# Moving latent pieces, gate products and the turning of v in the order of an RWKV stage

## The diff under test

The latent pieces are dealt out anew: group 0 takes tiles 0 to 4 (before 0 to 3), group 1 takes tile 5 alone (before 4 and 5). Tile 4 is cut into four single products, each between `cross` and `grow` of one of group 0's levels. In groups 1 to 3 the two halves of a tile stand behind `root` and behind `factors`, where before they stood behind `rows` and behind `decay` (and two halves of group 1 around `grow` of level 4). The gate product leaves `bonus` and goes ahead of `cross` 2, as a part of its own; v is turned behind the latent halves (in group 0 behind `factors`), and no longer in `turned`. While tile 4 is open, its bank is skipped in the rotation.

```
--- before.py
+++ after.py
@@ -149,7 +149,8 @@
 SHARED = {"abT": ("f", 0), "ab": ("g", 0), "ak": ("s", 0), "br": ("s", 256), "kr": ("t", 0)}
 
 
-LATENT = {0: (0, 1, 2, 3), 1: (4, 5), 2: (6,), 3: (7,)}
+LATENT = {0: (0, 1, 2, 3, 4), 1: (5,), 2: (6,), 3: (7,)}
+ONE_BY_ONE = (4,)
 WITH_LATENT = {6: 5, 7: 6}
 
 
@@ -157,27 +158,29 @@
 
     for m in LATENT[c]:
         last = WITH_LATENT.get(m, 4)
-        yield "latent", m, (0, 1)
-        yield "latent", m, tuple(range(2, last))
+        if m in ONE_BY_ONE:
+            for k in range(last):
+                yield "latent", m, (k,)
+        else:
+            yield "latent", m, (0, 1)
+            yield "latent", m, tuple(range(2, last))
 
 
 def rwkv_prepare(c):
 
     piece, land = latent_pieces(c), iter(LATENT[c])
-    parts = ["rows", "latent", "decay", "latent", "mix", "root", "factors", "landed", "late", "first", "second", "masks",
-             ("cross", 2), "others", ("grow", 2), "hats", "bonus", "turned", "keyed"]
+    parts = ["rows", "decay", "mix", "root", "latent", "factors", "latent", "value", "landed", "late", "first", "second", "masks",
+             "gate", ("cross", 2), "others", ("grow", 2), "hats", "bonus", "turned", "keyed"]
     if c == 0:
         parts = ["rows", "decay", "latent", "latent", "mix", "latent", "latent", "root", "landed", "latent", "latent", "factors", "landed",
-                 "late", "first", "second", "landed", "masks", ("cross", 2), "others", ("grow", 2), "hats", "bonus", "turned",
+                 "value", "late", "first", "second", "landed", "masks", "gate", ("cross", 2), "others", ("grow", 2), "hats", "bonus", "turned",
                  "latent", "latent", "keyed"]
     for lev in LEVELS[1:]:
-        parts += [("cross", lev), ("grow", lev)]
+        parts += [("cross", lev)] + ["latent"] * (c == 0) + [("grow", lev)]
         if lev == 4 and c == 0:
             parts += ["landed"]
-        if lev == 4 and c == 1:
-            parts[-1:] = ["latent", ("grow", 4), "latent"]
-        if lev == 8 and c == 1:
-            parts[-1:] = ["landed", ("grow", 8)]
+        if lev == 32 and c == 0:
+            parts += ["landed"]
     for part in parts + ["read"]:
         if part == "latent":
             yield next(piece)
@@ -256,9 +259,9 @@
     if part == "latent":
         return [f"wp{c}"] if n[0] == 0 else []
     blocks = [f"b{x}{c}_{hh}" for x in "fgst" for hh in range(2)]
-    return {"rows": [f"ru{c}", f"ra{c}"], "decay": [f"rkk{c}"], "bonus": [f"rb{c}", f"rg{c}"], "late": [],
+    return {"rows": [f"ru{c}", f"ra{c}"], "decay": [f"rkk{c}"], "bonus": [f"rb{c}"], "gate": [f"rg{c}"], "value": [f"rt{c}_v"], "late": [],
             "mix": [], "root": [], "factors": [], "hats": [], "masks": [], "others": [], "landed": [],
-            "turned": [f"rt{c}_{x}" for x in "vbka"], "first": blocks[0:4], "second": blocks[4:],
+            "turned": [f"rt{c}_{x}" for x in "bka"], "first": blocks[0:4], "second": blocks[4:],
             "keyed": [f"rwk{c}"], "cross": [f"ix{c}_{n}"], "grow": [f"iy{c}_{n}"] + ([f"iz{c}_{n}"] if n != 32 else []),
             "read": [f"rta{c}_{pp}" for pp in range(2)] + [f"riv{c}"],
             "step": ([f"cu{c}_{n}"] if n else []) + [f"cy{c}_{n}"] + ([f"cs{c}_{n}"] if n < NCH - 1 else []), "state": [],
@@ -328,8 +331,23 @@
 HALF_BANKS, VALUE_BANK, SCORE_BANKS = (2, 3), 0, (4, 5, 1, 7, 6)
 
 
+KEPT_JOB, KEPT_UNTIL = "wp4", "ru1"
+
+
 def job_banks(sec, names):
 
+    if sec == "A":
+        banks, at, kept = [], 0, None
+        for name in names:
+            if name == KEPT_UNTIL:
+                kept = None
+            if at == kept:
+                at = (at + 1) % BANKS["A"]
+            banks.append(at)
+            if name == KEPT_JOB:
+                kept = at
+            at = (at + 1) % BANKS["A"]
+        return banks
     if sec != "L":
         return [n % BANKS[sec] for n in range(len(names))]
     first, behind = names.index("ds0_0_0"), names.index("rs0_0")
@@ -924,14 +942,16 @@
                 pe.e.wait_ge(*pe.emptied(f"rb{c}"))
                 pe.e.wait_ge(*pe.nth("rkr", c + 1))
                 mm(bank_of(f"rb{c}")[:, :], cc("blk64"), W["YB"], start=True, stop=True).then_inc(pe.fills(f"rb{c}"), 1)
+            elif part == "gate":
                 pe.e.wait_ge(*pe.emptied(f"rg{c}"))
                 if c == 0:
                     pe.e.wait_ge(*pe.nth("gl_in", 1))
                 mm(bank_of(f"rg{c}")[:, :], par(w1, W1, "g2", c * P, P), RAW[:, 13, 1:513], start=True, stop=True).then_inc(pe.fills(f"rg{c}"), 1)
             elif part == "latent":
                 latent_half(pe, c, n)
+            elif part == "value":
+                turn_feature(pe, c, "v", RAW[:, 8 + c, 1:513])
             elif part == "turned":
-                turn_feature(pe, c, "v", RAW[:, 8 + c, 1:513])
                 pe.e.wait_ge(*pe.nth("hats", c + 1))
                 for x, src in (("b", W["BH"]), ("k", W["KH"]), ("a", W["AT"])):
                     turn_feature(pe, c, x, src)
@@ -1271,8 +1291,11 @@
                 if c >= 2:
                     sc.e.wait_ge(*sc.nth("rw_out", c - 1))
                 act_(W[f"G{q}"], bank_of(f"rg{c}")[:, :], ACT.Copy).then_inc(sc.takes(f"rg{c}"), 1)
+            elif part == "value":
+                sc.e.wait_ge(*sc.filled(f"rt{c}_v"))
+                act_(W[f"TKV{q}"], bank_of(f"rt{c}_v")[:, :], ACT.Copy).then_inc(sc.takes(f"rt{c}_v"), 1)
             elif part == "turned":
-                for x, d in (("v", f"TKV{q}"), ("b", f"TKB{q}"), ("k", f"TKK{q}"), ("a", "TKA")):
+                for x, d in (("b", f"TKB{q}"), ("k", f"TKK{q}"), ("a", "TKA")):
                     sc.e.wait_ge(*sc.filled(f"rt{c}_{x}"))
                     act_(W[d], bank_of(f"rt{c}_{x}")[:, :], ACT.Copy).then_inc(sc.takes(f"rt{c}_{x}"), 1)
             elif part == "keyed":
@@ -1490,7 +1513,7 @@
             V.tensor_tensor_scan(W["L"], cc("scan_keep"), W["LW"], 0.0, ALU.mult, ALU.add).then_inc(dv.tells("scan"), 1)
 
         def rwkv_dve(dv, part, c, n):
-            if part in ("early", "latent"):
+            if part in ("early", "latent", "gate", "value"):
                 return
             if part == "landed":
                 return add_latent_half(dv, c)
```

## What the kernel has to compute

```
mla_out = rms_norm(mla_group(...), g_mla_out)        # 512 wide: rows 0 to 3 of H, by 128 features
rw_out = rwkv7_group(...)                            # 512 wide: rows 4 to 7 of H
x = x + jnp.concatenate([mla_out, rw_out], axis=-1) @ w_o
...
def rwkv7_group(feat, ...):
    ...
    w = -jax.nn.softplus(-(w0 + jnp.tanh(wl) @ w2)) - 0.5
    a = jax.nn.sigmoid(a0 + al @ a2)
    g = jax.nn.sigmoid(gl) @ g2                      # the gate product
    kk = kk * lax.rsqrt(jnp.sum(kk * kk, axis=-1, keepdims=True) + 1e-12)
    ...
    def step(state, inp):
        r_t, k_t, v_t, kk_t, b_t, d_t = inp
        sa = jnp.einsum('bhvk,bhk->bhv', state, -kk_t)
        state = (state * d_t[:, :, None, :] + sa[..., None] * b_t[:, :, None, :]
                 + v_t[..., None] * k_t[:, :, None, :])
        return state, jnp.einsum('bhvk,bhk->bhv', state, r_t)
    _, y = lax.scan(step, state0, ...)
    ...
    return (y * g)
```

## Where the time went without the edit

| | |
|---|---|
| median of 3 runs | 2308.6 us |
| the profiled execution | 2309.98 us |
| its span | 2308.1 us |
| TensorE busy | 2246.5 us (97%) |
| VectorE busy | 1319.1 us (57%) |
| ScalarE busy | 763.8 us (33%) |
| where the change acts | about 225 to 430 us of the span |

### Its profile

The page is one execution under the profiler, slowest core; times in us unless marked ns, Lnnn a source line. Parts: engine busy times, 40 slices in busy tenths (PEclk is TensorE's granted clock), DMA queues, the critical chain, the costliest instruction groups (busy, mean ns, idle before and its releaser), DMA issues.

```text
span 2308.1 us, 31278 instructions
## 1 busy us (share of the span) xinstructions
PE 2246.5 (97%) x12630; PEld 1660.5 (72%) x12630; DVE 1319.1 (57%) x2195; ACT 763.8 (33%) x1212; POOL 716.0 (31%) x331
## 2 busy tenths in 40 slices
PE   8989889989999999999999999999999999999999
PEld 3555666644444886788888888888767887888887
DVE  6775666456656478743666774115975345767700
ACT  3555223231112435422333332234443234333311
POOL 4430000110000331344444444444223444444443
PEclk9999999999999999999999999999999999999999
DMA  4252000479998322133333332233212333333322
GB/s 181 73 137 76 36 3 2 185 275 418 420 420 340 133 83 64 55 94 98 93 99 93 99 99 77 90 109 105 72 57 82 92 100 91 100 92 101 92 97 86
DMA packets 78865, 289.71 MB, mean 126 GB/s; under 512 B 7232, under 2 KB 8640, under 8 KB 78208
## 3 DMA queue, kind: packets, MB, share of 16 engines
q1 hardware_dynamic: 75808, 281.43, 36.1%
q0 software_dynamic: 1152, 4.19, 0.5%
q10 hardware_dynamic: 1760, 2.06, 0.3%
HBM read 277.90 MB, written 18.15 MB: 128 GB/s over the span
## 4 chain that ended last, share of the span: by engine, by line
PE 90%; DVE 6%; issue 2%; ACT 1%; DMA 0%; POOL 0%; DVEq 0%; SPq 0%; another core or an unknown queue 0%; ACTq 0%
PE bank L2272 13%; PE bank L2274 13%; PE bank L2273 13%; PE bank L1817 5%; PE bank L2431 3%; PE bank L2433 3%; PE bank L2432 3%; DVE arena L535 3%; PE bank L1845 2%; PE bank L1072 2%; PE bank L2257 2%; PE bank L2258 2%; PE bank L2259 2%; PE bank L695 1%; DVE arena L541 1%
## 5 line engine op out<-in xcount | busy, mean ns | idle before, releaser
L1992 POOL TENSOR_TENSOR ring_low<-ring,W_high 128x1024 fp32r<-128x1024 f32 x252 | 607.6, 2411 | 1078.9 <-ACT W_high L545 1078.9
L545 ACT ACTIVATE W_high<-ring 128x1024 fp32r<-128x1024 f32 x264 | 279.8, 1060 | 846.0 <-PE bank L2274 543.2
L2272 PE MATMUL bank<-H_high,W_high 128*128 128x512 f32 x1408 | 555.0, 394 | 0.4 <-DVE arena L541 0.4
L2274 PE MATMUL bank<-H_high,ring_low 128*128 128x512 f32 x1408 | 548.9, 390 | 0.0
L2273 PE MATMUL bank<-H_low,W_high 128*128 128x512 f32 x1408 | 548.6, 390 | 0.0
L2272 PEld LDWEIGHTS bank<-H_high,W_high 128*128 128x128 f32 x1408 | 264.7, 188 | 69.9 <-issue 14.8
L2274 PEld LDWEIGHTS bank<-H_high,ring_low 128*128 128x128 f32 x1408 | 264.7, 188 | 55.5
L2273 PEld LDWEIGHTS bank<-H_low,W_high 128*128 128x128 f32 x1408 | 264.8, 188 | 55.0 <-issue 1.4
L535 DVE TENSOR_TENSOR arena<-bank,root 128x512 f32<-128x512 f32 x116 | 79.7, 688 | 198.8 <-PE bank L2274 198.4
L541 DVE SCALAR_TENSOR_TENSOR arena<-arena 128x512 f32<-128x512 f32 (+2 forms) x64 | 118.0, 1844 | 99.1 <-ACT arena L549 98.6
L535 DVE TENSOR_TENSOR arena<-arena 128x512 f32<-128x512 f32 (+5 forms) x181 | 158.8, 880 | 7.2 <-DMA arena<-in_p 3.0
(11 more groups left out here) (304 smaller groups left out, 3347.5 us busy)
## 6 DMA issues: line engine op xcount, KB each, us to landing
ring<-in_stream SPq DMA_DIRECT2D x287, 512.0 KB, 3.6
arena<-in_stream SPq DMA_DIRECT2D x22, 2048.0 KB, 19.2
arena<-in_stream SPq DMA_DIRECT2D x18, 1024.0 KB, 17.6
ring<-in_stream SPq DMA_DIRECT2D x5, 2048.0 KB, 16.5
H<-in_stream SPq DMA_DIRECT2D x5, 2048.0 KB, 21.0
sorted_x<-in_zero_row SPq DMA_DIRECT2D x4, 2048.0 KB, 13.5
arena<-sorted_x SPq DMA_DIRECT2D x15, 512.0 KB, 12.7
cst<-in_stream SPq DMA_DIRECT2D x7, 1024.0 KB, 18.2
```

The source lines that it names most:

```text
L545: return S.activation(o, i, f)
L1992: return G.tensor_tensor(ring_low[:, slot, :], ring[:, slot, :], W_high[:, s % 2, :].bitcast(F32), ALU.subtract)
L2272: mm(ps[:, :], wh[:, k, :], H_high[:, k, :], start=k == 0, stop=False)
L2274: i = mm(ps[:, :], wl[:, k, :], H_high[:, k, :], start=False, stop=k == KD - 1)
```

## Timing with the edit

About level: a run takes 0.45% more time than it did.

| | before | changed |
|---|---|---|
| median | 2309.0 us (6 runs) | 2319.8 us (6 runs, 2314.5 to 2323.8) |
| ratio to before | | 1.0045, 95% interval 1.0034 to 1.0055 |
| span of the profiled execution | 2308.1 us | 2319.4 us |

The change made the kernel slower by 10.8 us. By the ratio's interval, that is 8 to 13 us.

The account below looks back on a forecast made before the run. TensorE throughput was taken as the bound, except a serial ScalarE and VectorE chain at the start of groups 1 to 3. Gains of 1 + 1 + 0.5 + 3.5 + 0.5 = 6.5 us, taken as 6, gave 2302.6 us (2296.5 to 2308.5).

Parts of the forecast that it names:

- The halves go into the hole of 2.5 us: Start of groups 1 to 3: latent halves behind root and factors gain 1 us in groups 2 and 3 each, 0.5 in group 1.
- The rival: Groups 1 to 3: the clock falls earlier, onto the latent products; kernel takes 2312 us; chance of any slower result 0.07.
- The gate product fills waits behind the masks, 0.5 us in total with the turned v: Behind the masks: gate product and turned v run inside existing waits, gaining 0.5 us in total.
- Piece 5 leaves group 1's levels, 3.5 us: Group 1's levels: both latent halves of piece 5 leave, gaining 1.77 us for the first and 3.5 us for both.
- about nothing: Group 0's levels: piece 4's four single products go into waits of 0.87 us each and cost about nothing.

## Review

### Why the prediction was wrong

The forecast was 6 us faster, 2302.6 us; the kernel became 10.8 us slower.

- **Main cause.** In groups 1 to 3 a latent half (four records, 1.98 us) ran while TensorE waited for ScalarE ahead of the decay product (a table load of 1.28 us, two tanh, a square), and so kept its granted clock up. The change moved it out. TensorE then stood idle 2.4 to 2.7 us there, the granted clock fell to half within about 1 us of the decay product's start (before: 7 to 10 us behind it; both worked out from the mean clock of stretches of 4 us), and the latent halves ran under it: 3.3 to 3.8 us for a first half that took 1.98 us. With useless products put into that idle time and nothing else changed, the clock stayed at 1.00 and the kernel took 2310.8 us; with the halves put back alone it took 2310.0 us. The changed kernel takes 2319.8 us, and the kernel before 2309.0 us. So 9 to 10 us, nearly all of the 10.8 us, come back once TensorE has work in that wait. The fall itself costs the changed kernel 8.9 us (the stretches from the decay product to level 2's first product took 58.0 us, and 49.1 us with the useless products). The kernel before has a fall of its own, later and shorter (mean clock of 0.95 from 272 to 430 us, against 0.91), and no run shows what that one costs; so how much of the loss is more clock lost, and how much is VectorE's longer waits for the halves, stays open.
- **"The halves go into the hole of 2.5 us."** This step failed. It was to gain 2.5 us in groups 1 to 3 together; from the decay product to level 2's first product they took 14.7 us more (43.3 us before, 58.0 us now), of which the gate product is 3.4 us. A hole isn't filled by moving into it work from another hole: the hole ahead of the decay product opened, of the same size, and the clock followed it. The old place cost next to nothing (0.5 to 0.8 us of idle time were left behind it), so there was little to win by leaving it. Only VectorE's waits for step 1 behind the second half were real (0.70, 1.55 and 2.41 us in the three groups), and they were won (VectorE took step 1's result without a wait), then lost again to waits for step 2 and for the addition to X: 1.44 and 1.79 us in group 1, 1.69 and 2.65 us in group 2, 2.43 and 5.45 us in group 3. With the useless products, at full clock, the waits for step 2 were gone, and those for the addition were still 1.65, 2.50 and 3.36 us.
- **The rival was named, and priced too low in chance and in time.** "The fall of the clock comes earlier and lies on the latent products" is what happened; it had 0.07 with all else that is slower, and 2312 us where 2319.8 us were measured. Besides the fall, it left out the new waits and the gate product. What pointed to it was in the same table of stretches that gave the hole: the kernel before lost its clock after 1.48 us busy in 4 us, and taking 1.98 us of products out of the stretch 324 to 328 us, 3.25 us busy, was bound to leave about as little (it left 1.33 us). The mean clock from 272 to 430 us fell from 0.95 to 0.91. The Trainium skill ("TensorE: Matmul & The Clock Gate", section "HAM oscillation — how this bites in real kernels") describes a kernel in which the wait ahead of each tile lets the tile's products start at the low clock. The trace agrees: 3.29 us for a latent half behind the wait, 1.98 us where the wait was filled.
- **"The gate product fills waits behind the masks, 0.5 us in total with the turned v."** This failed too, with its sign. The product needs a bank that the masks free, starts when level 2's first product could start, and holds it up 1.1 us in each group; in groups 1 to 3 about 0.5 us of that come back behind level 2, where the product no longer runs. With the gate product back alone the kernel took 2315.4 us, 4.4 us less, of which the traces show about 3 us. The wait was real, but the product couldn't begin in it. Turning v early cost the changed kernel nothing that the trace shows in groups 1 to 3 (0.60 us at full clock, while VectorE's work was the chain). Where the halves and the gate product were put back, it took 1.1 us under the fallen clock in each of these groups and gave back 0.6 us later, by the trace alone.
- **"Piece 5 leaves group 1's levels, 3.5 us."** Right in mechanism and nearly in size: the levels took 24.0 us and take 19.9 us, and 0.4 us of that gain are v's turning, which has left the same stretch. Tile 4's single products cost 0.7 us in group 0's levels (from 14.0 to 14.7 us), where "about nothing" was said. With only the tiles moved and v turned early, the kernel took 0.9991 of the time before, 2.1 us less, with an interval that just reaches no difference (0.9982 to 1.0001).

The sum by ratios: 9.0 us for the halves, 4.2 us for the gate product, less 2.1 us for the rest is 11.1 us, where 10.4 us (1.0045) were measured; the difference of 0.7 us is that halves and gate product put back together gave 12.5 us and not 13.2 us, and lies within the noise of these ratios (about 2 us each way).

### What to carry to other kernels

Before moving work out of a wait of TensorE, look at how busy the engine is around the place it leaves: work in a wait can be holding the clock, and then what it is worth is the clock for all that comes next. Put first into the idle time the work that is needed anyway. A fall of the clock that can't be avoided costs what TensorE does under it on the chain, long products and small ones alike: here 3.3 to 3.8 us for a latent half of 1.98 us, and 4.78 us for 160 records of small block products that take 17 ns each at full clock. A product that is to fill a wait must have its operands and its bank free when the wait begins; ask which instruction frees the bank.

### What the runs showed of the hardware

Nine useless products of 128x128 by 128x512, three in each of groups 1 to 3 (two ahead of the decay product, 1.98 us in group 1, and one ahead of scan step 1's product, 1.12 us), made the changed kernel 9 us faster: it did more work in less time. Without them the granted clock fell though TensorE never stood idle longer than 2.7 us in one piece there: between the idle times it did the decay product (1.1 us at full clock) and short products of the scan steps.

The changed kernel's six executions spread over 9.3 us (2314.5 to 2323.8 us), and their mean granted clocks over 0.992 to 0.988: 0.004 x 2320 us is about 9 us, though the clocks are rounded to 0.001, which is 2.3 us. The length of the fall differs from group to group too: within the one trace, group 3 had the low clock over its first latent half and most of its second (3.78 and 5.38 us), groups 1 and 2 over most of the first alone. The Trainium skill ("TensorE: Matmul & The Clock Gate", "Part 1: The HAM clock gate") gives the clock gate two states, 1.2 and 2.4 GHz, and says that the moment at which the clock rises varies from run to run. Stretches of the changed kernel that lie wholly in the fall show 0.50, which agrees with the levels, and the spread of its executions is in line with a moment that varies.
